# Retention by chunks with a carried state in place of all causal score tiles

**Profiler page.** How to read it: one execution, slowest core, us unless ns; L and a number is a source line. 1 busy time by engine, 2 the same in 40 slices (tenths; PEclk the granted TensorE clock), 3 DMA queues, 4 the chain that set the end, 5 groups by cost and what they waited for, 6 DMA issues and landing times.

```text
span 1221.4 us, 14991 instructions
## 1 busy us (share of the span) xinstructions
PE 1206.1 (99%) x5830; PEld 1004.2 (82%) x5830; DVE 275.4 (23%) x482; ACT 393.4 (32%) x615; POOL 521.0 (43%) x290
## 2 busy tenths in 40 slices
PE   7999999999999999999999999999999999999998
PEld 7888887898888888888898888678988888888886
DVE  4720057151111111000051131734211111110002
ACT  5222236443332223212242232744432223322210
POOL 4645431537434444444436334023634444345330
PEclk9999999999999999999999999999999999999999
DMA  7444302333223232232233234012322232232311
GB/s 280 132 121 147 104 1 72 101 102 123 95 95 103 87 102 98 91 104 90 83 105 121 102 113 147 18 36 75 119 101 103 86 103 91 97 103 86 104 52 69
DMA packets 33465, 120.96 MB, mean 99 GB/s; under 512 B 3683, under 2 KB 3939, under 8 KB 33164
## 3 DMA queue, kind: packets, MB, share of 16 engines
q1 hardware_dynamic: 30328, 109.94, 26.6%
q10 hardware_dynamic: 3092, 10.37, 3.0%
HBM read 116.87 MB, written 3.42 MB: 98 GB/s over the span
## 4 chain that ended last, share of the span: by engine, by line
PE 96%; DVE 1%; ACT 1%; POOL 1%; issue 1%; DMA 1%; DVEq 0%; POOLq 0%; SPq 0%
PE ps L866 29%; PE ps L867 29%; PE ps L868 29%; PE ps L1024 2%; PE ps L990 2%; PE ps L895 1%; PE ps L1010 1%; PE ps L1088 1%; PE ps L1079 1%; DMA x<-x_in 1%; POOL w_lo L244 0%; DVE work L654 0%; DVE work L715 0%; ACT work L459 0%; PE ps L1140 0%
## 5 line engine op out<-in xcount | busy, mean ns | idle before, releaser
L244 POOL TENSOR_TENSOR w_lo<-w_raw,w_hi 128x1024 fp32r<-128x1024 f32 x200 | 479.3, 2413 | 568.2 <-ACT w_hi L352 568.0
L866 PE MATMUL ps<-h_hi,w_hi 128*128 128x512 f32 (+1 forms) x1088 | 397.2, 365 | 0.3 <-DVE h_lo L660 0.3
L867 PE MATMUL ps<-h_lo,w_hi 128*128 128x512 f32 (+1 forms) x1088 | 396.5, 364 | 0.0
L868 PE MATMUL ps<-h_hi,w_lo 128*128 128x512 f32 (+1 forms) x1088 | 396.5, 364 | 0.0
L352 ACT ACTIVATE w_hi<-w_raw 128x1024 fp32r<-128x1024 f32 x201 | 210.1, 1056 | 334.2 <-DMA w_raw<-weights 327.2
L866 PEld LDWEIGHTS ps<-h_hi,w_hi 128*128 128x128 f32 x1088 | 205.4, 189 | 33.2 <-DVE h_lo L660 0.9
L868 PEld LDWEIGHTS ps<-h_hi,w_lo 128*128 128x128 f32 x1088 | 205.4, 189 | 32.4
L867 PEld LDWEIGHTS ps<-h_lo,w_hi 128*128 128x128 f32 x1088 | 205.4, 189 | 32.4
L866 PE MATMUL ps<-w_hi,prod_hi 128*128 128x512 f32 x352 | 137.3, 390 | 0.0
L868 PE MATMUL ps<-w_hi,prod_lo 128*128 128x512 f32 x352 | 137.1, 390 | 0.0
L867 PE MATMUL ps<-w_lo,prod_hi 128*128 128x512 f32 x352 | 137.1, 389 | 0.0
(11 more groups left out here) (105 smaller groups left out, 709.0 us busy)
## 6 DMA issues: line engine op xcount, KB each, us to landing
w_raw<-weights SPq DMA_DIRECT2D x201, 512.0 KB, 3.2
x<-x_in SPq DMA_DIRECT2D x4, 512.0 KB, 7.2
gain_pre<-norms ACTq DMA_DIRECT2D x4, 512.0 KB, 4.6
gain_post<-norms ACTq DMA_DIRECT2D x4, 512.0 KB, 4.6
minus_f<-forget_rows ACTq DMA_DIRECT2D x1, 2048.0 KB, 10.9
out<-x SPq DMA_DIRECT2D x3, 512.0 KB, 2.6
bias_rows<-bias_row ACTq DMA_DIRECT2D x1, 1280.0 KB
decay<-decay_in ACTq DMA_DIRECT2D x1, 1024.0 KB
```

The source lines that it names most:

```text
L244: nc.gpsimd.tensor_tensor(w_lo[:, c % RING], w_raw[:, c % RING], w_hi[:, c % RING].bitcast(F32), ALU.subtract).then_inc(lo_done, 1)
L866: mm(to, held[0], moved[0], start=start, stop=False)
L867: mm(to, held[0], moved[1], start=False, stop=False)
L868: return mm(to, held[1], moved[0], start=False, stop=stop)
```

**Old kernel.**

| what | value |
|---|---|
| median of 3 runs | 1223.32 us (1223.29 to 1223.35) |
| profiled execution | 1223.16 us, its span 1221.4 us |
| TensorE (PE) busy | 1206.1 us, 99% of the span |
| VectorE (DVE) / ScalarE (ACT) / GpSimd (POOL) busy | 275.4 / 393.4 / 521.0 us |
| chain that ended last | PE 96%, every other engine 1% or less |
| granted TensorE clock | 1.0 |

**Task.**

```python
def retention(q, k, v, pos):            # 4 heads, 512 positions, head size 128
    c = RET_CHUNK                       # 128, so n = 4 chunks
    log_g = jnp.log1p(-jnp.power(2.0, -5.0 - jnp.arange(h)))
    q = rotary(q, pos) * (d ** -0.5)
    k = rotary(k, pos)
    inner = jnp.where(diff >= 0, jnp.exp(log_g * jnp.maximum(diff, 0.0)), 0.0)
    q_dec = jnp.exp(log_g * (idx + 1.0))
    k_dec = jnp.exp(log_g * (c - 1.0 - idx))
    chunk_dec = jnp.exp(log_g * c)
    def step(state, inp):
        qi, ki, vi = inp
        sc = jnp.einsum('bhqd,bhkd->bhqk', qi, ki) * inner
        o = (jnp.einsum('bhqk,bhkv->bhqv', sc, vi)
             + jnp.einsum('bhqd,bhdv->bhqv', qi, state) * q_dec)
        state = state * chunk_dec + jnp.einsum('bhkd,bhkv->bhdv', ki * k_dec, vi)
        return state, o
    _, o = lax.scan(step, state0, (to_chunks(q), to_chunks(k), to_chunks(v)))
# then, per head and row: subtract the mean, divide by the deviation, gate with silu
```

**Change tried.** Scores are formed only within a tile of 128 positions: four tiles for a head, in one bank, masked and decayed by one VectorE operation. For what lies further back, a state is carried. The keys of the first three tiles are transposed on TensorE, scaled row by row on ScalarE, and multiplied with the values into three outer products; VectorE accumulates these into three states, each step using the one before. The output of a tile is its scores with its values, plus, from the second tile on, its queries with the state. The query's decay is taken out of the table and applied in the centring. The decay table shrinks from 512 columns for each head to 128, with three columns of factors for each head, and the order of the steps on each engine changes.

```diff
-        decay = arena("decay", [P, RET, SEQ], 56)
+        decay = arena("decay", [P, RET * P + 3 * RET], 56)
...
+            def scale_keys(h):
+                act.wait_ge(ret_k_turned, h + 1)
+                if h >= 2:
+                    act.wait_ge(ret_kv, h - 1)
+                nc.scalar.activation(ret_k_rows(h), ps[:, 2, 0:PAST * P], ACT.Copy,
+                                     scale=ret_column(0, h)).then_inc(ret_k_scaled, 1)
+            act.wait_ge(tables_landed, 16 * 4)
+            scale_keys(0)
             copy_moba_v(0)
+            scale_keys(1)
+            scale_keys(2)
             squares_of(0)
+            scale_keys(3)
             squares_of(1)
...
             def decays(h):
-                for j in range(TILES):
-                    vec.wait_ge(ret_scored, 4 * h + j + 1)
-                    if h >= 2:
-                        vec.wait_ge(ret_out, h - 1)
-                    nc.vector.tensor_tensor(probs_t[:, h % 2, j, 0:SEQ - j * P], ps[:, j, 0:SEQ - j * P],
-                                            decay[:, h, 0:SEQ - j * P], ALU.mult).then_inc(ret_decayed, 1)
+                vec.wait_ge(ret_scored, h + 1)
+                if h >= 2:
+                    vec.wait_ge(ret_out, h - 1)
+                nc.vector.tensor_tensor(ret_probs(h).rearrange("p (t q) -> p t q", q=P),
+                                        ps[:, 1 - h % 2, :].rearrange("p (t q) -> p t q", q=P),
+                                        by_tile_table(h), ALU.mult).then_inc(ret_decayed, 1)
+            def states(h):
+                to, kv, chunk = ret_states(h), ps[:, 3, :], float(np.exp(P * log_g[h]))
+                vec.wait_ge(ret_kv, h + 1)
+                if h >= 2:
+                    vec.wait_ge(ret_out, h - 1)
+                nc.vector.tensor_copy(to[:, cols(0)], kv[:, cols(0)]).then_inc(ret_first, 1)
+                vec.wait_ge(ret_first, h + 1)
+                nc.vector.scalar_tensor_tensor(out=to[:, cols(1)], in0=to[:, cols(0)], scalar=chunk, in1=kv[:, cols(1)],
+                                               op0=ALU.mult, op1=ALU.add).then_inc(ret_second, 1)
+                vec.wait_ge(ret_second, h + 1)
+                nc.vector.scalar_tensor_tensor(out=to[:, cols(2)], in0=to[:, cols(1)], scalar=chunk, in1=kv[:, cols(2)],
+                                               op0=ALU.mult, op1=ALU.add).then_inc(ret_state, 1)
...
-                own(nc.vector.tensor_scalar(mean, mean, 1.0 / HEAD, None, ALU.mult))
-                nc.vector.tensor_tensor(by_tile(ret_y_rows[:, h, :]), bank, mean.unsqueeze(2).to_broadcast([P, TILES, HEAD]),
-                                        ALU.subtract).then_inc(ret_centred, 1)
+                own(nc.vector.tensor_scalar(mean, mean, ret_column(2, h), None, ALU.mult))
+                nc.vector.scalar_tensor_tensor(
+                    out=by_tile(ret_y_rows[:, h, :]), in0=bank, scalar=ret_column(1, h),
+                    in1=mean.unsqueeze(2).to_broadcast([P, TILES, HEAD]),
+                    op0=ALU.mult, op1=ALU.subtract).then_inc(ret_centred, 1)
...
-            for h in range(RET):
-                decays(h)
-                if h:
-                    centre(h - 1)
-                if h >= 2:
-                    norm(h - 2)
+            decays(0)
+            decays(1)
+            states(0)
+            states(1)
+            decays(2)
+            centre(0)
+            states(2)
+            decays(3)
+            centre(1)
+            norm(0)
+            states(3)
+            centre(2)
+            norm(1)
...
+            def ret_keys(h):
+                if h:
+                    pe.wait_ge(ret_k_scaled, h)
+                else:
+                    pe.wait_ge(gate_done, 3)
+                for t in range(PAST):
+                    last = nc.tensor.transpose(ps[:, 2, cols(t)], ret_qk[:, RET + h, cols(t)], ident[:])
+                last.then_inc(ret_k_turned, 1)
             def ret_scores(h):
-                for j in range(TILES):
-                    if h >= 1:
-                        pe.wait_ge(ret_decayed, 4 * (h - 1) + j + 1)
-                    else:
-                        pe.wait_ge(gate_done, j + 1)
-                    mm(ps[:, j, 0:SEQ - j * P], ret_qk[:, RET + h, cols(j)], ret_qk[:, h, j * P:SEQ],
-                       start=True, stop=True).then_inc(ret_scored, 1)
+                if h >= 2:
+                    pe.wait_ge(ret_decayed, h - 1)
+                else:
+                    pe.wait_ge(gate_done, 2 - h)
+                for t in range(TILES):
+                    last = mm(ps[:, 1 - h % 2, cols(t)], ret_qk[:, RET + h, cols(t)], ret_qk[:, h, cols(t)],
+                              start=True, stop=True)
+                last.then_inc(ret_scored, 1)
+            def ret_outer(h):
+                pe.wait_ge(ret_k_scaled, h + 1)
+                if h:
+                    pe.wait_ge(ret_state, h)
+                else:
+                    pe.wait_ge(gate_done, 4)
+                for t in range(PAST):
+                    last = mm(ps[:, 3, cols(t)], ret_k_rows(h)[:, cols(t)], ret_v[:, t, h * HEAD:(h + 1) * HEAD],
+                              start=True, stop=True)
+                last.then_inc(ret_kv, 1)
             def ret_output(h):
-                pe.wait_ge(ret_decayed, 4 * h + 4)
+                pe.wait_ge(ret_decayed, h + 1)
+                pe.wait_ge(ret_state, h + 1)
                 if h >= 2:
                     pe.wait_ge(ret_centred, h - 1)
-                for i in range(TILES):
-                    for j in range(i + 1):
-                        last = mm(ps[:, 4 + 2 * (h % 2), cols(i)], probs_t[:, h % 2, j, cols(i - j)],
-                                  ret_v[:, j, h * HEAD:(h + 1) * HEAD], start=j == 0, stop=j == i)
+                for t in range(TILES):
+                    last = mm(ps[:, 4 + 2 * (h % 2), cols(t)], ret_probs(h)[:, cols(t)],
+                              ret_v[:, t, h * HEAD:(h + 1) * HEAD], start=True, stop=t == 0)
+                    if t:
+                        last = mm(ps[:, 4 + 2 * (h % 2), cols(t)], ret_qk[:, h, cols(t)],
+                                  ret_states(h)[:, cols(t - 1)], start=False, stop=True)
                 last.then_inc(ret_out, 1)
...
             moba_values(0)
+            ret_keys(0)
             ret_scores(0)
             ret_scores(1)
+            ret_outer(0)
+            ret_keys(1)
+            ret_scores(2)
             ret_output(0)
-            ret_scores(2)
+            ret_outer(1)
+            ret_keys(2)
+            ret_scores(3)
             ret_output(1)
+            ret_outer(2)
+            ret_keys(3)
             moba_values(1)
-            ret_scores(3)
             ret_output(2)
+            ret_outer(3)
```

More of the change, by code:

```diff
@@ L183, in build @@
             sem(n) for n in ("forget_logit", "forget_log", "f_ready", "f_stored", "f_landed"))
+        ret_k_turned, ret_k_scaled, ret_kv, ret_first, ret_second, ret_state = (
+            sem(n) for n in ("ret_k_turned", "ret_k_scaled", "ret_kv", "ret_first", "ret_second", "ret_state"))
         ret_scored, ret_decayed, ret_out, ret_centred, ret_summed, ret_rstd, ret_normed, ret_y = (
@@ L203, in cols, with ret_probs, ret_k_rows, ret_states @@
             return slice(t * P, (t + n) * P)
+        PAST = TILES - 1
+        log_g = np.log1p(-(2.0 ** (-5.0 - np.arange(RET))))
+        def ret_probs(h):
+            return probs_t[:, h % 2, 0, :]
+        def ret_k_rows(h):
+            return probs_t[:, h % 2, 1, 0:PAST * P]
+        def ret_states(h):
+            return probs_t[:, h % 2, 2, 0:PAST * P]
+        def ret_column(n, h):
+            return decay[:, RET * P + n * RET + h:RET * P + n * RET + h + 1]
         @block.sync
@@ L774, in _, with by_tile_table @@
             vec.wait_ge(rel_landed, 16)
+            def by_tile_table(h):
+                return decay[:, cols(h)].unsqueeze(1).to_broadcast([P, TILES, P])
             def decays(h):
-                for j in range(TILES):
-                    vec.wait_ge(ret_scored, 4 * h + j + 1)
-                    if h >= 2:
-                        vec.wait_ge(ret_out, h - 1)
-                    nc.vector.tensor_tensor(probs_t[:, h % 2, j, 0:SEQ - j * P], ps[:, j, 0:SEQ - j * P],
-                                            decay[:, h, 0:SEQ - j * P], ALU.mult).then_inc(ret_decayed, 1)
+                vec.wait_ge(ret_scored, h + 1)
[16 more added lines that the diff above has]
+                                               op0=ALU.mult, op1=ALU.add).then_inc(ret_state, 1)
             def by_tile(row):
@@ L987, in attention @@
                             pe.wait_ge(evacuated, first + 2 * FOX + n + 1)
+                        elif bank == 1:
+                            pe.wait_ge(ret_decayed, RET - 1)
+                        elif bank == 2:
+                            pe.wait_ge(ret_k_scaled, RET)
                         else:
-                            pe.wait_ge(ret_decayed, 4 * (RET - 1) + bank + 1)
```

(11 more changed lines are left out.)

**Forecast.** TensorE, busy 99% of the span, was taken as the bound: 0.97 us less a head, 3.9 us for four, less 0.3 us of waiting, a gain near 3.6 us, so 1219.8 us, 8 times in 10 between 1218.7 and 1221.6.

**After the run.** The edit hardly moved the run time (-0.29%).

The kernel after takes 1219.68 us (median of 8 runs, 1219.59 to 1219.83) where the kernel before took 1223.26 us beside it: 3.58 us less, a ratio of 0.9971 with a 95% interval of 0.9962 to 0.9980. The profiled execution took 1219.83 us, its span 1218.0 us. TensorE is busy 1203.6 us of it, still 99%, and the chain that ended last is 95% TensorE.

What follows compares the result with a forecast made beforehand.

Steps and rivals of the forecast that it cites:

- Fewer products: TensorE's retention scores and outputs: 14 products a head, 3.02 us, against 4.31 us before, at 0.216 us for 128 columns.
- the sum: TensorE's retention work for a head, products and transposes together: 3.34 us, 0.97 us less than before.
- Three transposes: TensorE's added key transposes for retention: 0.32 us a head, from four transposes measured at 0.43 us.
- 0.3 us of waits for heads 0 and 1: TensorE waiting for VectorE's states: 0.1 to 0.2 us each; heads 2 and 3 hide theirs behind MoBA value products.
- the three state steps: VectorE's dependent steps of 128 columns: about 0.28 us each, some 0.9 to 1.0 us with their handovers.
- ScalarE's scaling: ScalarE's scaling of 384 key columns: 0.48 us, the cost of its copy of that shape.
- VectorE's shorter mask: VectorE's mask in retention: from four operations, 0.69 us widest and 0.28 us narrowest, to one of 0.69 us.
- The attention that follows: The attention after retention: released by the last output, it should move ahead with it; no size given.
- The way to a slower kernel: Exposed scaling, states and handovers in four heads: 7.6 us, less 3.9 us saved, gives 1227.0 us; slower by over 0.2%: 0.04.

**Why the prediction was right, and where its terms were off.**

The prediction said 1219.8 us, and 1219.68 us was measured. The main cause of the 3.58 us is that TensorE, which never stands idle for long in this stage, has fewer columns to form: 14 products of 128 columns for a head where there were 20 (ten of the twenty lay in four products of up to 512 columns). Leaving out, in the kernel before, the 24 products that carry key tiles to queries two and three tiles on, with VectorE's mask, the table and the order untouched, gave 5.06 us (1223.27 to 1218.21 us). The new form gives back part of that: 1.30 us of transposes on TensorE (four heads of 0.32 to 0.33 us), and 0.28 us of waits. 5.06 less 1.58 is 3.48 us, and 3.58 was measured. The number of instructions is not the cause: the profile counts 5,830 on TensorE before and 5,842 after, twelve more, as many as there are transposes.

- Fewer products, priced at 0.216 us for 128 columns. The step held, with a price 4% low for products of that width: two heads' scores, eight products, took 1.79 us, 0.224 us each. The kernel before was priced low as well, 4.31 us a head where its pieces over all heads average 4.37 us; its outputs, priced at 2.16 us from one head, took 2.22 to 2.24 us in the others. The second miss makes up for half of the first: without waits a head went from 4.37 to 3.46 us, 0.91 us less where the sum said 0.97, so 3.6 us for four heads where it said 3.9. With the waits the forecast was a gain near 3.6 us; the stage lost 3.46 us and the kernel 3.58 us. That the time came within 0.12 us of the forecast is in part luck. By the Trainium skill, page "FP8 and Floating Point Precision", section "TensorE Precision Notes", a true float32 product goes through the array in four passes. By the Trainium skill, page "TensorE: Matmul & The Clock Gate", section "Wait — 56ns, not 53.3ns?", matmuls of 128 columns back to back start 55.6 ns apart at the full clock. Four of these are 0.222 us, an estimate from the two pages; the trace agrees with 0.224 us, at a granted clock of 1.00 in this stage, though it shows two records for a product and not the passes.
- Three transposes at 0.32 us a head. They took 0.33 us. The prediction counted those ahead of the outputs of heads 0 and 1 twice over, as a cost and as cover for VectorE's states, and allowed for the wait that is left. A run shows that they are cover: without any transposes (the states are then those of other keys) the kernel took 1219.11 us, only 0.57 us less. The transposes of heads 1 and 2 fill a wait for VectorE's state steps that lasts 1.28 us with them and 1.29 us without.
- 0.3 us of waits for heads 0 and 1, none for heads 2 and 3. The trace shows 0.28 us in heads 0 and 1, and the three state steps took 0.94 us (158.09 to 159.03) where 0.9 to 1.0 was forecast. The outputs of heads 2 and 3 take 1.56 us with no wait in front of them: 5.5 us of MoBA value products lie ahead of head 2's, and 6.55 us of MoBA scores and value products ahead of head 3's.
- ScalarE's scaling at 0.48 us, the price of its copy of that shape. This term was too low: it took 0.577 us. It cost no time, since TensorE has 1.79 us of scores to form while the first scaling runs.
- VectorE's shorter mask. The prediction listed it but gave it no price, and it is needed. With three more operations for each head put on VectorE, so that its mask work has 1,280 columns as before and not 512, and nothing else changed, the kernel took 1221.42 us, 1.74 us more: two masks stand ahead of the first states, which began 1.74 us later behind them, and the first output waited 1.36 us openly. About half of the gain would be lost without that shortening, though none of the gain comes from it: in the kernel before, where no state step stood behind the masks, TensorE's matmuls show no wait for the long mask in this stage.
- The attention that follows moves ahead with the last output, as forecast: what comes behind the stage takes 1037.0 us before and 1036.8 us after.
- The way to a slower kernel, four heads of exposed handovers at 1.9 us each, did not come about. In the order of the steps as it stands, TensorE has 1.2 us of work between the outer products and the output that needs their states; no run changed that order alone.

**What to carry to other kernels.**

Where one engine is busy nearly all the time, count its work first: here each product of 128 columns left out paid 0.21 us (5.06 us for 24), and the steps that the new form adds on other engines cost only what its order of issue fails to cover. Measure that cover: here it is 1.2 us of TensorE work against a chain of 1.28 us, so taking the transposes out of the cover gained nothing there, while 0.87 us more for each of the first two masks on VectorE took back half of the gain. Before removing work from the busy engine, ask whether it fills a wait.

**What the runs showed of the hardware.**

The instructions whose factor is read per partition took longer in this case than those without one. ScalarE's copy of 128x384 took 479 ns in the kernel before and the scaling of that shape 577 ns, 98 ns more. By the Trainium skill, page "ScalarE: Activation LUTs", section "What ACT_TABLE_LOAD costs", each such operand adds about 93 ns to an ACTIVATE, and the trace agrees with its 98 ns.

On VectorE the centring of 512 columns went from 691 to 750 ns when the query decay became a per-partition factor in it, and the scaling of the means, on only four columns, from 170 to 230 ns: 59 and 60 ns, at both widths. The centring also changed from a plain subtraction to a multiplication and a subtraction in one instruction. That seems to be the smaller part: the state steps, which do a multiplication and an addition with a constant factor, took 286 to 288 ns, near the 280 ns of the plain product of that width.
